# State space output ahead of the third pair's scores in a hybrid encoder layer

### What is the reference?

```python
def chunk_attention(q, k, v, rel_bias):
    ...
    s = jnp.einsum('bnqhd,bnkhd->bnhqk', q, kb).astype(jnp.float32) * (ATTN_HEAD_DIM ** -0.5)
    s = s + rel_bias_matrix(rel_bias).astype(jnp.float32)[None, None]
    ...
    pr = jax.nn.softmax(s, axis=-1).astype(vb.dtype)
    o = jnp.einsum('bnhqk,bnkhd->bnqhd', pr, vb)
    return o.reshape(b, l, ATTN_WIDTH)

def s5_mixer(u, a_re, a_im, log_dt, b_re, b_im, c_re, c_im, d_skip, w_glu, b_glu):
    ...
    _, _, s_re, s_im = lax.associative_scan(_complex_affine_combine, elems, axis=1)
    y = (jnp.einsum('blgp,ghp->blgh', s_re, c_re.astype(f32))
         - jnp.einsum('blgp,ghp->blgh', s_im, c_im.astype(f32)))
    y = y + d_skip.astype(f32).reshape(SSM_GROUPS, SSM_GROUP_DIM) * ug
    y = jax.nn.gelu(y.reshape(bsz, l, SSM_WIDTH)).astype(u.dtype)
    return y * jax.nn.sigmoid(y @ w_glu + b_glu)
```

### Which lines change?

On TensorE the scores of the third pair go behind the state space output instead of ahead of it. On ScalarE the exponentials of heads 4 and 5 go behind the copies of the first two heads' transposed probabilities. On VectorE the third pair's biases and row maxima go behind the value weights' lower part and the normalisations of heads 2 and 3, and its normalisations go behind the moves of the transposed probabilities of heads 2 and 3.

```diff
@@ ScalarE
             exps(3)
             ac.wait_ge(S["s_moved"], 64)
             y_copy(0)
-            exps(4)
             y_copy(1)
-            exps(5)
             y_copy(2)
             v_copy(1)
             pt_copy(0)
             pt_copy(1)
+            exps(4)
+            exps(5)
             for m in range(3):
                 ac.wait_ge(S["yin_ready"], m + 1)
@@ TensorE
             v_tile(0, V_BANKS[0])
-            pe.wait_ge(S["s_read"], 4)
-            scores(2)
-
             pe.wait_ge(S["s_moved"], 64)
...
                 last.then_inc(S["pe_y"], 1)
 
+            pe.wait_ge(S["s_read"], 4)
+            scores(2)
             pe.wait_ge(S["y_evac"], 1)
             v_split(1, V_BANKS[1])
@@ VectorE
             row_max(2)
             row_max(3)
-            add_bias(4)
-            add_bias(5)
-            row_max(4)
-            row_max(5)
             dv.wait_ge(S["xw_hi_set"], 10)
             dv.wait_ge(S["pe_v"], 1)
             for (lo, hi), upper in zip(WV_PARTS, wv_hi):
@@
             normalise(2)
             normalise(3)
+            add_bias(4)
+            add_bias(5)
+            row_max(4)
+            row_max(5)
             dv.wait_ge(S["gelu_done"], 1)
             tt(wg_lo[:], w_glu.rearrange("p k n -> p (k n)"), wg_hi[:], ALU.subtract).then_inc(S["glu_lo_set"], 1)
-            normalise(4)
-            normalise(5)
             dv.wait_ge(S["y_out"], 96)
@@
             pt_move(2)
             pt_move(3)
+            normalise(4)
+            normalise(5)
             for m in range(3):
                 dv.wait_ge(S["gelu_done"], m + 2)
```

### What does the profiler show before the change?

One profiled execution on the slowest core, in us unless ns is written; L12 is line 12 of the kernel. 1 busy time (PEld: TensorE's weight loads), 2 busy tenths in 40 slices (PEclk: granted clock), 3 DMA queues, 4 the chain that ended last, 5 costly groups with the idle time before them and its releaser, 6 DMA issues.

```text
span 421.4 us, 5711 instructions
## 1 busy us (share of the span) xinstructions
PE 407.3 (97%) x2209; PEld 244.7 (58%) x2209; DVE 262.5 (62%) x469; ACT 140.1 (33%) x245; POOL 110.6 (26%) x140
## 2 busy tenths in 40 slices
PE   8899999999999999999999999999999999999991
PEld 4677655459996557888587876333333333333371
DVE  2999994999885999999988333111110112224887
ACT  4721236259666892214620101011111011111244
POOL 3831258348072706000001640011101111000000
PEclk9999999999999999999999999999999999999998
DMA  7994003350569994111662239999999999978213
GB/s 267 430 403 139 25 26 60 76 131 27 149 275 367 396 427 158 50 51 50 259 292 102 98 89 380 425 394 422 422 417 421 417 408 414 423 267 310 89 51 150
DMA packets 33643, 102.77 MB, mean 244 GB/s; under 512 B 14898, under 2 KB 16098, under 8 KB 26832
## 3 DMA queue, kind: packets, MB, share of 16 engines
q1 hardware_dynamic: 26048, 92.79, 56.7%
q0 software_dynamic: 4016, 7.97, 5.6%
q10 hardware_dynamic: 3552, 1.65, 1.4%
HBM read 93.29 MB, written 15.24 MB: 258 GB/s over the span
## 4 chain that ended last, share of the span: by engine, by line
PE 76%; issue 11%; DVE 6%; DMA 3%; POOL 1%; ACT 1%; DVEq 0%; POOLq 0%; ACTq 0%
PE bank L1378 20%; PE bank L1388 10%; PE bank L1226 8%; PE bank L999 7%; PE bank L1213 4%; PE bank L1373 3%; PE bank L1014 3%; PE bank L1039 3%; PE bank L1062 2%; PE bank L1071 2%; PE bank L1035 2%; PE bank L1129 2%; DVE gelu_lower L1740 2%; POOL slot_scratch L625 1%; PE bank L1186 1%
## 5 line engine op out<-in xcount | busy, mean ns | idle before, releaser
L1378 PE MATMUL bank<-region_a,region_g 128*64 128x512 f32 (+1 forms) x224 | 77.8, 594 | 0.0
L1956 DVE TENSOR_TENSOR region_c<-region_c,bank 128x256 f32<-128x256 f32 x12 | 5.1, 421 | 64.7 <-ACT region_c L954 64.7
L1388 PE MATMUL bank<-region_a,region_c 128*64 128x512 f32 (+1 forms) x160 | 43.7, 596 | 0.0
L1378 PE MATMUL bank<-region_b,region_g 128*64 128x512 f32 (+1 forms) x96 | 42.4, 594 | 0.0
L1378 PE MATMUL bank<-region_c,region_g 128*32 128x512 f32 (+1 forms) x96 | 42.4, 594 | 0.0
L1378 PE MATMUL bank<-region_h,region_g 128*64 128x512 f32 (+1 forms) x96 | 42.4, 595 | 0.0
L1949 DVE COPY region_g<-bank 128x512 f32<-128x512 f32 x24 | 15.5, 686 | 40.5 <-PE bank L1373 40.5
L1378 PEld LDWEIGHTS bank<-region_a,region_g 128*64 128x64 f32 (+1 forms) x224 | 22.2, 123 | 25.1 <-issue 24.4
L954 ACT ACTIVATE region_c<-bank 128x256 f32<-128x256 f32 x12 | 4.6, 383 | 83.9 <-PE bank L1378 83.9
L999 PE MATMUL bank<-region_e,region_a 128*128 128x512 f32 x64 | 28.0, 595 | 0.0
L1306 PE MATMUL bank<-ple_gate_upper,hidden_upper 128*128 128x512 f32 x64 | 25.7, 402 | 0.0
(11 more groups left out here) (375 smaller groups left out, 958.0 us busy)
## 6 DMA issues: line engine op xcount, KB each, us to landing
region_a<-in_w_exp_down SPq DMA_DIRECT2D x10, 1024.0 KB, 11.9
region_a<-in_w_exp_gate SPq DMA_DIRECT2D x7, 1024.0 KB, 8.1
region_a<-in_w_exp_up SPq DMA_DIRECT2D x7, 1024.0 KB, 12.0
expert_scratch<-zero_scratch SPq DMA_DIRECT2D x8, 512.0 KB, 12.9
region_b<-in_w_out SPq DMA_DIRECT2D x1, 3072.0 KB, 12.5
region_c<-in_w_ple_gate SPq DMA_DIRECT2D x2, 1536.0 KB, 12.7
region_b<-in_w_exp_gate SPq DMA_DIRECT2D x3, 1024.0 KB, 10.4
region_b<-in_w_exp_up SPq DMA_DIRECT2D x3, 1024.0 KB, 12.0
```

The source lines that it names most:

```text
L1378: return mm(out_[at:at + width].rearrange("p (u n) -> p u n", u=2), x[:, k, at:at + width], w[:, k], start=(k == 0), stop=(k == KD - 1), t ...
L1388: return mm(bank[banks[half]][at:at + width, :], act_e[:, r, 2, k * P + at:k * P + at + width], w[:, k, half * 512:half * 512 + 512], star ...
```

### How long did it take before?

| what | value |
|---|---|
| median of 3 runs | 423.17 us (422.98 to 423.28) |
| the profiled execution's own time, and its span | 423.11 us, 421.4 us |
| TensorE busy, share of the span | 407.3 us, 97% |
| VectorE, ScalarE, GpSimd busy | 262.5, 140.1, 110.6 us |
| granted TensorE clock, share of full speed | 0.996 |
| scores of one pair, TensorE | 2.43 us (94.44 to 96.87) |
| state space output, TensorE | from 96.80 to 107.73 us |
| biases and row maxima of the third pair, VectorE | from 96.91 to 103.84 us |
| copies of GELU's upper part, ScalarE | 1.67 us (120.02 to 121.69) |
| VectorE's idle time before it adds the skip term | 2.01 us, ended by the DMA from DRAM |

### What did the forecast say?

TensorE was taken as the bound: 0 gained there, about 2 us lost ahead of the gate projection, 423.2 + 2.0 = 425.2 us, range 423.2 to 427.4 us; slower by over 0.2% had chance 0.76.

### Did it help?

Run time went up by 1.1%.

The changed kernel takes 427.63 us (427.38 to 427.87) against 423.12 us for the kernel before: 1.0106 times as long, interval 1.0089 to 1.0124. It is slower, as forecast, but by 4.5 us and not by 2, just outside the range. The spans of the two profiled executions differ by as much: 426.1 and 421.4 us.

The account below looks back on a forecast made before the run.

Parts of the forecast that it names:

- nothing to gain: TensorE, third pair's scores to gate projection: idle only 0.22 and 0.63 us, so at most 0.85 us to give back.
- GpSimd holds VectorE: VectorE's operations on SBUF seem to stand still while GpSimd runs; normalisations held there too, the three GELU subtractions behind them.
- the GELU comes about 5 us later: ScalarE: GELU starts some 4.9 us later, at about 121.7, ends at 124.9; its upper copies end near 126.6.
- The prediction's one term: Ahead of the gate projection: GELU's lower part on VectorE ends near 130 to 131 us, losing about 2 us.
- The late exponentials: ScalarE: exponentials of heads 4 and 5 now stand before the GELU, 2.61 us per head, against 0.29 us of slack.

### Why was the prediction right in direction and wrong in size?

- **The cause.** The normalisations of heads 4 and 5 were put behind the moves of transposed probabilities on VectorE, at a time when GpSimd runs its pooling. Head 4's four multiplies took 6.50 us in place of about 1.27. The gate projection on TensorE needs two things that now come behind them: GELU's lower part on VectorE, done at 132.66 us in place of 128.60, and the transpositions of heads 4 and 5, ahead of which TensorE stood still for 3.40 us. It started at 133.34 us, 4.69 us late, and the kernel became 4.5 us longer. With these normalisations moved and nothing else changed, the kernel of before took 426.63 us, 1.0067 times as long as without the move (423.58 us beside it), so this step alone makes about two thirds of the change's 1.0106. With most of the pooling left out, the changed kernel took 424.03 us, and the wait was gone; with the pooling whole but started later, the multiplies took 1.28 us and the wait was gone too.
- **Right: nothing to gain.** The prediction said that TensorE had only 0.85 us of idle time to give back here. The output started 2.4 us earlier, but the matmuls were only swapped: the second tile of values starts at 107.54 us in both kernels.
- **Right: GpSimd holds VectorE.** It was read from one row of the kernel before (three subtractions in 6.41 us, ending just behind GpSimd's last operation) that VectorE's operations on SBUF stand still while GpSimd runs, and that the normalisations would be held there. They were: the same subtractions took 1.88 us with the pooling cut, and the multiplies 1.27. As a rule for all operations on SBUF it is too wide: the row maxima, which read SBUF, took 3.23 us beside GpSimd and without it. The Trainium skill, "SBUF — State Buffer", section "Who interferes with whom", says that the two engines share one pair of ports as an exclusive lock, which two-input operations and fast single-input ones of VectorE take. The traces agree: the two-input subtractions took 6.41 against 1.88 us, the single-input multiplies 6.50 against 1.27.
- **Right: the GELU comes about 5 us later.** It was forecast at 121.7 and started at 122.23 us; the upper copies were to end at 126.6 and ended at 127.1.
- **The step that failed.** The prediction's one term was 2 us: GELU's lower part would be done at 130 to 131 us, and the gate projection would wait for nothing else. The lower part was done at 132.66 us, 4.06 us later than before, so the term was half of what it had to be. Two pieces were short. The end of the pooling was taken from the kernel before (128.04 us) and came at 129.17. And behind that end VectorE still had the rest of head 4's multiplies (0.3 us), head 5's normalisation (1.4 us) and the three subtractions (1.89 us), 3.5 us in all; from the old end of the pooling they alone lead to 131.5. With matmuls put into TensorE's wait, so that its clock stayed up, the gate projection started at 132.66 us and waited 0.48 us for GELU's lower part: the held queue of VectorE is worth 4.0 of the 4.69 us by itself.
- **Missed: TensorE's own order and its clock.** TensorE must transpose heads 4 and 5 before the gate projection and could not start before head 4 was normalised, at 129.5 us; the prediction had no such step. Behind the 3.40 us of idle time the granted clock was 0.50 (1.2 GHz) from 130 to 133 us, and the 20 transpositions took 4.07 us in place of 2.66, so that they ended behind GELU's lower part and set the start at 133.34. At full clock, with the added matmuls, they took 2.72 us and GELU's lower part came last. So the wait and the lower clock together add the last 0.7 us. The Trainium skill, "TensorE: Matmul & The Clock Gate", Part 1, has 1.2 GHz as the level of an idle array. The trace agrees on the level, though the granted clock was still 1.00 while TensorE stood idle (127 to 129 us) and fell only when the transpositions had begun.
- **Missed: a second meeting with GpSimd.** The lower part of the value weights moved ahead of the third pair's biases, onto GpSimd's split of the values' input: 10.80 us in place of 3.41. So biases and maxima ended late, VectorE added the skip term 1.7 us later (117.71 against 116.03), and the pooling, which starts when that is done, ended at 129.17 us in place of 128.04. With the normalisations alone moved it ended at 127.84, and there the gate projection started 1.34 us earlier than in the changed kernel (132.00 against 133.34), as much as the pooling ended earlier (1.33 us). By the trace this is where the rest, beyond the late normalisations, comes from; no run undid it alone. TensorE's 0.57 us wait for a bank that was still being read adds nothing to it: the 3.40 us wait comes behind it and would have been that much longer.
- **The late exponentials** were the prediction's first charge. Beside the late normalisations they add nothing that can be measured (426.71 us with both moved, 426.63 with the normalisations alone). They show only once the pooling is cut: then the reordering still costs 1.73 us, and TensorE waits 1.38 us for ScalarE's copies behind the late GELU.

### What carries over to other kernels?

When work moves on one engine, list who waits for each moved piece in the program order of the other engines, and follow each of these paths to where they meet: here GELU's lower part (132.66 us) and the transpositions (133.34 us). When a piece is held until another engine is done, count from the end that this engine will have after the change, and add all that is still queued behind (here GpSimd ended 1.1 us later, and GELU's lower part 3.5 us behind it in place of 0.6; the forecast had 2 us for all of it). Before work on SBUF moves on VectorE, look at what GpSimd runs in the new place: a multiply group of 1.3 us cost 6.5 there. Holding the other engine's work back moves the meeting rather than removes it, unless there is slack behind (1.7 us of wait came back in the run that tried).

### What did the runs show of the hardware?

- VectorE and GpSimd took turns, operation by operation. Head 4's four multiplies spread over GpSimd's three operations of 1.27, 2.52 and 2.34 us; one by one they took 1.29, 0.3, 2.54 and 2.56 us, and no run tried whether one long operation in their place would lose less. In the split of the value operands both lost: 10.80 against 3.41 us and 11.33 against 9.05.
- Eight maxima over rows took 3.23 us and a pair's biases, read from PSUM, 3.7 us, beside GpSimd (at 96.91 to 103.84 us before) as without it (at 109.61 to 116.53 us after).
- TensorE's granted clock fell to 0.50 behind 3.40, 2.54, 2.48 and 2.47 us of idle time, and stayed at 1.00 behind 1.38 and 1.74 us. Behind the 2.54 us (both normalisations and exponentials late) it was still 1.00 from 128 to 129 us, with the transpositions begun at 128.03, and 0.50 from 130 on; there they took 3.65 us and not 4.07.
